# A hybrid decoder trunk on one core: the last expert group's sums go from PSUM into x, and the squares are summed before the meeting

## The edit

For the last group, VectorE takes the sums from PSUM, multiplies them with gate2 and adds them to x at once (`last_sums`). What the seven groups before have gathered in `moe.y` is scaled and added to x during the last group, ahead of that group's products of gate and up. TensorE sums the squares right behind its own last `slot_sums`, before the meeting. The output leaves in two transfers of four chunks each.

```diff
--- before.py
+++ after.py
@@ -367,7 +367,7 @@
 
         GROUPS = NE // GE
         SPARSE = dict(picks=7, gather_mm=21, gathered_kept=7, weighted_picks=8, spread_turned=8, spread_copied=8, gate_act=16,
-                      hidden=16, hidden_turned=16, hidden_kept=16, slot_out_copied=16, slot_sum_mm=64, down_added=64, moe_step=30)
+                      hidden=16, hidden_turned=16, hidden_kept=16, slot_out_copied=16, slot_sum_mm=64, down_added=64, moe_step=33)
         m = {n: ctx.enter_context(nc.semaphore(n)) for n in SPARSE}
 
         dsem = {n: ctx.enter_context(nc.semaphore("dense_" + n)) for n in
@@ -571,9 +571,6 @@
                             for k in range(KT8):
                                 add_squares(0, k)
                     mod_turn(11)
-                else:
-                    for k in range(KT8):
-                        add_squares(2 * l, k)
                 pe.wait_ge(loads, l * LOADS + LOADS_A)
                 for k in range(KT8):
                     pe.wait_ge(sem["h_done"], 2 * KT8 * l + k + 1)
@@ -1102,10 +1099,6 @@
                         pe.wait_ge(dsem["down_mm"], 8 * u + 8)
                         pe.sem_inc(used, 4)
 
-            def final():
-                for k in range(KT8):
-                    add_squares(2 * DEPTH, k)
-
             meet(pe)
             for l in range(DEPTH):
                 stage_a(l)
@@ -1135,8 +1128,9 @@
                     for g in range(GROUPS):
                         group(l, g)
                     slot_sums(GROUPS * l + GROUPS - 1, range(8))
+                for k in range(KT8):
+                    add_squares(2 * l + 2, k)
                 meet(pe)
-            final()
             meet(pe)
 
 
@@ -1967,6 +1961,9 @@
                     picks(l, g + 1)
                 if g:
                     slot_sums(G - 1)
+                if g == GROUPS - 1:
+                    dve.wait_ge(m["down_added"], 8 * G)
+                    step(dve, add_moe(l))
                 for pair, n_up in enumerate((8, 16)):
                     dve.wait_ge(m["gate_act"], 2 * G + pair + 1)
                     dve.wait_ge(used, 6 * NE * l + 6 * GE * g + n_up)
@@ -1991,13 +1988,27 @@
                         dve.wait_ge(dsem["down_mm"], 8 * u + d + 1)
                         tt(Mo.y[:, d, :], Mo.y[:, d, :], PS[:, 4 + d % 4, 0:T], A_).then_inc(dsem["down_added"], 1)
 
-            def add_moe(l, k):
-
-                y, modT, tmp = moe.y[:, k, :], mods[l], rr[:, 0:64]
-                c(stt(xT[:, k, 0:SEQ], y[:, 0:SEQ], modT[:, 40 + k, 0:1], xT[:, k, 0:SEQ], M_, A_))
-                c(tt(tmp.rearrange("p (b i) -> p b i", b=DB), y[:, SEQ:T].rearrange("p (b i) -> p b i", b=DB), spread(modT[:, 40 + k, 1:9], 2, 8), M_))
-                tt(xT[:, k, SEQ:T], xT[:, k, SEQ:T], tmp, A_).then_inc(sem["x_ready"], 1)
-                dve.wait_ge(sem["x_ready"], KT8 * l + k + 1)
+            def add_moe(l):
+
+                modT, tmp = mods[l], v3(rv, 0, KT8, NS)
+                step(dve, tt(tmp.rearrange("p k (b i) -> p k b i", b=DB), moe.y[:, :, SEQ:T].rearrange("p k (b i) -> p k b i", b=DB),
+                             spread(modT[:, 40:48, 1:9], 3, 8), M_))
+                step(dve, tt(xT[:, :, SEQ:T], xT[:, :, SEQ:T], tmp, A_))
+                for k in range(KT8):
+                    i = stt(xT[:, k, 0:SEQ], moe.y[:, k, 0:SEQ], modT[:, 40 + k, 0:1], xT[:, k, 0:SEQ], M_, A_)
+                return i
+
+            def last_sums(l):
+
+                G, modT = GROUPS * l + GROUPS - 1, mods[l]
+                for d in range(8):
+                    o, tmp = PS[:, 6 + d % 2, 0:T], rr[:, NS * (d % 2):NS * (d % 2) + NS]
+                    dve.wait_ge(m["slot_sum_mm"], 8 * G + d + 1)
+                    stt(xT[:, d, 0:SEQ], o[:, 0:SEQ], modT[:, 40 + d, 0:1], xT[:, d, 0:SEQ], M_, A_)
+                    tt(tmp.rearrange("p (b i) -> p b i", b=DB), o[:, SEQ:T].rearrange("p (b i) -> p b i", b=DB),
+                       spread(modT[:, 40 + d, 1:9], 2, 8), M_).then_inc(m["down_added"], 1)
+                    dve.wait_ge(m["down_added"], 8 * G + d + 1)
+                    tt(xT[:, d, SEQ:T], xT[:, d, SEQ:T], tmp, A_).then_inc(sem["x_ready"], 1)
 
             def final():
                 row_scales(2 * DEPTH, 4 * DEPTH)
@@ -2028,16 +2039,16 @@
                     with dve.Fori(0, NE // 4) as it:
                         dense_group(it)
                         barrier(dve)
+                    own[dve] = outside
+                    add_moe(l).then_inc(sem["x_ready"], KT8)
                 with dve.Else():
                     own[dve] = [m["moe_step"], SPARSE["moe_step"] * l]
                     for g in range(GROUPS):
                         group(l, g)
-                    slot_sums(GROUPS * l + GROUPS - 1)
-
-                    dve.wait_ge(m["down_added"], 8 * GROUPS * (l + 1))
+                    last_sums(l)
+                    dve.sem_inc(sem["dve_step"], 2)
                 own[dve] = outside
-                for k in range(KT8):
-                    add_moe(l, k)
+                dve.wait_ge(sem["x_ready"], KT8 * (l + 1))
                 meet(dve)
             final()
             meet(dve)
@@ -2084,9 +2095,11 @@
                 pool.wait_ge(outputs, l * OUTS + OUTS)
 
             def final():
-                pool.wait_ge(sem["h_scaled"], 2 * DEPTH * KT8 + KT8)
-                dma(y, mT_[:, :], outputs)
-                pool.wait_ge(outputs, DEPTH * OUTS + 16)
+                for half in range(2):
+                    pool.wait_ge(sem["h_scaled"], 2 * DEPTH * KT8 + 4 * half + 4)
+                    cs = slice(4 * T * half, 4 * T * half + 4 * T)
+                    dma(y[:, cs], mT_[:, cs], outputs)
+                pool.wait_ge(outputs, DEPTH * OUTS + 32)
 
             pre()
             meet(pool)
```

## What the kernel has to compute

```python
def block(x, c, pos, p, cache):
    mod = (jax.nn.silu(c) @ p['w_ada'] + p['b_ada'])[:, None, :]
    shift1, scale1, gate1, shift2, scale2, gate2 = jnp.split(mod, 6, axis=-1)
    h = rmsnorm(x, p['g_norm1']) * (1.0 + scale1) + shift1
    mixed, new_state = token_mixing(h, pos, p, cache)
    x = x + gate1 * mixed
    h = rmsnorm(x, p['g_norm2']) * (1.0 + scale2) + shift2
    x = x + gate2 * hier_moe(h, ...)   # top 1 of 4 groups, then top 2 of its 8 SwiGLU experts
    return x, new_state
...
    y_prompt = rmsnorm(xp, g_final)
    y_sample = rmsnorm(xs, g_final)
```

## Baseline

| | |
|---|---|
| time before, median of 3 runs | 2113.04 us (2104.05 to 2121.15) |
| the profiled execution's own time | 2108.11 us |
| its span | 2106.3 us |
| granted TensorE clock, mean | 0.931 of full speed |
| PE busy | 1872.1 us (89%) |
| DVE busy | 555.9 us (26%) |
| ACT busy | 368.5 us (17%) |
| the chain that ended last | PE 75%, SPq 10%, DMA 6%, DVE 4%, issue 3% |

### Profiler output for the unedited kernel

The page is one execution under the profiler, slowest core; times in us unless marked ns, Lnnn a source line. Parts: engine busy times, 40 slices in busy tenths (PEclk is TensorE's granted clock), DMA queues, the critical chain, the costliest instruction groups (busy, mean ns, idle before and its releaser), DMA issues.

```text
span 2106.3 us, 24153 instructions
## 1 busy us (share of the span) xinstructions
PE 1872.1 (89%) x9680; PEld 953.8 (45%) x9680; DVE 555.9 (26%) x1246; ACT 368.5 (17%) x673; POOL 35.3 (2%) x59
## 2 busy tenths in 40 slices
PE   4799667898999999999969994778799999999995
PEld 2477534454444444444436772334444444444442
DVE  0164355533001111011035543554300111101103
ACT  1121134312111010110113102433101101111011
POOL 0000100000000000000000001000000000000000
PEclk9899789889699999999989996989879999999998
DMA  9622389939699999999952208984439999999991
GB/s 399 262 101 71 117 323 342 347 143 365 252 417 375 400 376 382 370 384 392 376 204 80 80 18 295 342 324 185 160 143 416 371 402 375 376 379 369 403 380 82
DMA packets 111863, 609.74 MB, mean 289 GB/s; under 512 B 13219, under 2 KB 15524, under 8 KB 49922
## 3 DMA queue, kind: packets, MB, share of 16 engines
q1 hardware_dynamic: 108690, 595.77, 71.7%
q0 software_dynamic: 3056, 12.35, 1.8%
HBM read 602.26 MB, written 5.81 MB: 289 GB/s over the span
## 4 chain that ended last, share of the span: by engine, by line
PE 75%; SPq 10%; DMA 6%; DVE 4%; issue 3%; ACT 1%; POOL 1%; DVEq 0%; POOLq 0%; ACTq 0%; PEldq 0%
PE PS L1013 31%; PE PS L980 11%; PE PS L591 10%; PE PS L992 7%; SPq L467 5%; SPq L457 4%; PE PS L927 3%; DMA ring<-in_w_ada 3%; PE PS L523 2%; PE PS L549 1%; PE PS L535 1%; DMA ring<-in_w_down 1%; SPq L490 1%; DMA ring<-in_pool_kv 1%; DVE big L1480 1%
## 5 line engine op out<-in xcount | busy, mean ns | idle before, releaser
L1013 PE MATMUL PS<-ring,big 128*64 128x512 f32 x3072 | 680.3, 597 | 6.6 <-ACT big L1152 6.0
L1013 PEld LDWEIGHTS PS<-ring,big 128*64 128x64 f32 x3072 | 214.6, 137 | 427.1 <-issue 418.1
L1152 ACT ACTIVATE big<-PS 128x512 f32<-128x512 f32 (+8 forms) x202 | 145.7, 731 | 1122.1 <-PE PS L1013 394.1
L1480 DVE TENSOR_TENSOR big<-big,PS 128x320 f32<-128x320 f32 (+4 forms) x172 | 88.1, 519 | 741.2 <-PE PS L992 429.0
L980 PE MATMUL PS<-big 128*128 128x256 f32 (+1 forms) x768 | 239.3, 443 | 2.9 <-DVE big L1930 2.2
L591 PE MATMUL PS<-mT,ring 128*128 128x320 f32 x768 | 216.3, 441 | 0.0
L980 PEld LDWEIGHTS PS<-big 128*128 128x128 f32 (+1 forms) x768 | 135.4, 203 | 103.1 <-issue 91.2
L591 PEld LDWEIGHTS PS<-mT,ring 128*128 128x128 f32 x768 | 146.8, 193 | 63.3 <-issue 6.2
L992 PE MATMUL PS<-big 128*128 128x320 f32 x512 | 145.8, 438 | 2.2 <-ACT big L1152 2.2
L992 PEld LDWEIGHTS PS<-big 128*128 128x128 f32 x512 | 94.8, 190 | 62.5 <-issue 22.7
L523 PE MATMUL PS<-cst,big 128*128 128x128 f32 (+4 forms) x472 | 80.5, 296 | 10.5 <-DVEq L389 9.4
(11 more groups left out here) (287 smaller groups left out, 1229.5 us busy)
## 6 DMA issues: line engine op xcount, KB each, us to landing
ring<-in_w_gate SPq DMA_DIRECT2D x128, 1024.0 KB, 9.5
ring<-in_w_up SPq DMA_DIRECT2D x128, 1024.0 KB, 8.7
ring<-in_w_down SPq DMA_DIRECT2D x128, 1024.0 KB, 7.7
ring<-in_pool_kv SPq DMA_DIRECT2D x256, 256.0 KB, 8.7
ring<-in_w_ada SPq DMA_DIRECT2D x48, 1024.0 KB, 14.0
big<-in_windows SPq DMA_DIRECT2D x16, 2432.0 KB, 8.5
ring<-in_w_in SPq DMA_DIRECT2D x24, 1024.0 KB, 7.2
ring<-in_w_out SPq DMA_DIRECT2D x8, 1024.0 KB, 8.6
```

The lines of the kernel that those rows point to most:

```text
L1013: i = mm(PS[SLOTS * x:SLOTS * x + SLOTS, out_bank + half, :], stationary(k, x), w, start=(k == 0), stop=(k == steps - 1))
L1152: return nc.scalar.activation(out, in_, ACT.Copy)
L1480: return V.tensor_tensor(out, a, b, op)
```

## A guess before measuring

The prediction took the chain at both ends of the expert stage, with nothing beside it, as the bound. Gaps 18.7 us and output 1.6 us gave 20.3: 2113.0 - 20.3 = 2092.7, stated as 2092.5 us, 8 times in 10 between 2082 and 2103.

## On the chip

The edit saved 1.4% of the run time.

| | before | after |
|---|---|---|
| time, median | 2116.78 us (2104.05 to 2127.82, 13 runs) | 2086.53 us (2077.68 to 2101.06, 13 runs) |
| ratio, 95% interval | | 0.9864 (0.984 to 0.9887) |
| profiled execution, span | 2106.3 us | 2085.2 us |
| granted TensorE clock, mean | 0.931 | 0.926 |

The account below looks back on a forecast made before the run.

Parts of the forecast that it names:

- Both gaps go: At the expert stage's end in both layers, TensorE's 9.6 us waits vanish; net of what is given back, 18.7 us saved.
- VectorE keeps pace with the slot sums: Last slot sums: VectorE needs about 1.04 us a chunk against TensorE's 1.11 us, so it does not fall behind.
- The early addition of the seven groups fits ahead of the product of gate and up: Last group: the addition takes some 5.2 us before the first pair's product, about 1.6 us stay, nothing is lost.
- The output in two halves is worth 1.6 us: Kernel's end: half of the 5.6 us output goes ahead of the last four chunks, saving an estimated 1.6 us.
- The sums of squares only move: Both layers' ends: the squares follow the slot sums directly; the forecast's sum counted no saving from shorter squares.
- Within 1% a little likelier than faster by more: Whole kernel: chance 0.51 for within 1%, 0.47 for faster by over 1%, 0.02 for slower by over 1%.
- The granted clock could fall and make the kernel slower: Whole kernel, strongest slower case: mean clock 0.91 in place of 0.931 adds some 36 us, ending at 2129 us.

## Review

### Why the prediction was right, and the term it lacked

The main cause of the gain: at the end of both expert stages TensorE used to stand still for 9.6 us, while VectorE walked eight chunks of x through the addition (three instructions and 1.04 us a chunk), ScalarE squared the last one and the engines met. The changed kernel has no such gap: the sums of squares begin where the last slot sums end. Counted from the start of those sums to the norm's first instruction, layer 0's end went from 25.9 to 13.8 us and layer 1's from 25.5 to 13.3 us. With 1.55 us at the output that is 26 us: 18.7 of idle TensorE (two gaps less what is given back), 5.7 of squares that no longer run at the low clock, 1.55 of output. The measured gain is 24 to 34 us (ratio 0.9864, 0.984 to 0.9887).

The forecast of 2092.5 us had 2086.53 inside its range of 2082 to 2103, but its saving of 20.3 us lies below the measured interval: the mechanism was right, and one term, the squares, was mis-sized. With that term put right the sum gives 2087 us. That this meets 2086.53 so closely is luck: the forecast started from a median of 2113.04 us (3 runs), 13 runs of the same kernel gave 2116.78, and between the two medians of 13 runs the gain is 30 us.

Point by point:

- *Both gaps go, 9.6 us each, less 0.5 us for the meeting behind them: 18.7 us.* Right: the two ends shrank by 24.4 us, of which 5.7 are the shorter squares. The 0.5 us all fell to layer 0, where the norm begins 0.57 us behind the squares and not 0.04; in layer 1 it is 0.1 us in both. With only the squares put back behind the meeting, 22.9 of the 26 us were kept; with only the squares moved ahead and the walk left, 12.4 us were gained. The walk was the larger part, and the two overlap.
- *VectorE keeps pace with the slot sums.* Right: it starts a chunk every 1.08 us and waits 0.20 us for TensorE before each but the first, though it now reads PSUM.
- *The early addition of the seven groups fits ahead of the product of gate and up, with 1.6 us to spare.* Right: it took 4.7 us and not the 5.2 of the estimate, and the product was ready 1.95 us before TensorE turned it.
- *The output in two halves is worth 1.6 us.* Right: 13.24 us became 11.69 from the norm to the end, and one transfer in the changed kernel gave 13.23 again. Of the transfers themselves, 1280 KB took 4.8 us from issue to landing and 640 KB 3.3 us, so by these two rows, as an estimate, some 1.8 us belong to no byte. The Trainium skill, page "DMA: Bandwidth & Descriptors", section "Anatomy of one DMA — SWDGE (gpsimd) path", puts the fixed part of such a transfer at about 2.0 us, to which the time of the bytes is added. The two rows agree with it within 0.2 us.
- *The sums of squares only move.* This is the mis-sized term: they were carried along at the 6.9 and 7.4 us that they took in the kernel before, and took 4.3 us, which is 5.7 us less in the two layers together. By the granted clock they had run mostly at 1.2 GHz, because TensorE had been idle for 9.6 us, in which the clock fell; after the change TensorE comes to them straight from the slot sums, at 2.4 GHz. With nothing else altered than 16 products of constants in the gap of the kernel before, the squares took 4.6 us and the ends shrank by 5.1 us. The sum should have been 26 us and not 20.3, 2087 us from the same start. The kernel before's granted clock of 0.50 in the squares' first 4 us would have told it, had it been read. The Trainium skill, page "TensorE: Matmul & The Clock Gate", Part 1, section "What's actually happening", has it as a rule: the low clock is the resting state, work releases it and idleness brings it back. The traces agree: 0.50 behind the 9.6 us of idleness, 1.00 where there was none.
- *Within 1% a little likelier than faster by more.* The point lay at 0.97% and the measured gain is 1.36%; the missing 5.7 us separate the two, as far as the traces show: 26 us are 1.23%. The other 3 us between 26 and the middle of the measured interval are inside its width and were seen in no stretch.
- *The granted clock could fall and make the kernel slower.* It did not fall because of the change: over 13 runs of the changed kernel its mean lay between 0.919 and 0.937 with a median of 0.931, over 19 runs of the kernel before between 0.916 and 0.932 with a median of 0.922. The profiled execution of the changed kernel did have the lower mean, 0.926 against 0.931, and the stretch between its layers' ends was 7.6 us longer. But the same code took 969.80 us there in the kernel with one output transfer, so no run shows this to be an effect of the change.

A little is given back: layer 1's first products (16 instructions of 128x320 behind the norm, which begin at a granted clock of 0.50 in both, after more than 8 us without TensorE work) took 7.33 us in the changed kernel and 6.40 in the one before. In six traces the three kernels in which VectorE still walks over x behind the slot sums have 6.0 to 6.4 us and the three without that walk 6.9 to 7.3, so some 0.8 us seem to belong to the change; why was not tried, and with one trace of each it is not shown.

### What to carry to other kernels

Removing an idle gap of TensorE is worth more than its length when the work behind it ran at the low clock: read the granted clock of the instructions that follow the gap, and add what they get back. Two edits that shorten the same serial stretch are to be priced together; at the two layers' ends the squares moved ahead were worth 12 us alone, VectorE's sums straight into x 21, both together 24. Effects of a few microseconds in a program that varies by over 20 from run to run are found in the stretch where they arise, measured from one fixed event to another, not in the whole time.

### What the runs showed of the hardware that was not expected

- Behind a gap of 9.6 us the granted clock was 0.50 (1.2 GHz) when the work resumed; gaps of 1.0 and 1.5 us left it at 1.00 (2.4 GHz). The 16 instructions of 128x320 in float32 took 4.3 to 4.6 us at the high clock, and 6.9 to 7.4 us where the first of them, for over half of that time, ran at the low one.
- With TensorE working 0.81 us in every 1.04 us, behind a gap of 2.3 us, the granted clock stayed at 1.00 in one layer. In the other it fell to 0.50 two chunks later (from 2082.55 us) and was back at 1.00 for the last two chunks, from 2086.70. The windows of that kernel (squares ahead, walk left), layer 0 and then layer 1:

```profile
1082.78:1086.90 4.12, 3.22 (x8) 1.18 (x8) 3.73 (x12) 1.88 (x4) 0.00 (x0) 1.00 0.00 0
1086.90:1091.00 4.10, 3.22 (x8) 1.19 (x8) 2.35 (x9) 1.41 (x3) 0.00 (x0) 1.00 0.00 0
...
2080.50:2084.00 3.50, 3.03 (x7) 1.48 (x8) 3.15 (x11) 1.41 (x3) 0.00 (x0) 0.76 0.00 0
2084.00:2088.60 4.60, 4.14 (x10) 1.63 (x9) 2.87 (x10) 1.88 (x4) 0.00 (x0) 0.81 0.00 0
```

  The lower clock cost nothing there: the last chunk of squares began 18.48 us behind the start of the slot sums in both layers, at VectorE's pace. What decides between the two was not tried.
- The same TensorE work between the two layers' ends took from 968.3 to 981.2 us in six executions. Of the 12.9 us between the fastest (the kernel before) and the slowest (the same with the gap filled), 8.7 arise in the first 150 us, and the granted clock goes with them. In the last part of those 150 us, from the second `rv<-PS` of 128x320 to the first of 128x640, TensorE is busy without a break in all six. That part took 46.7 to 46.8 us in three executions, with a mean granted clock of 0.93, and 49.9 us in the three others, with 0.86, so more of the same work ran at 1.2 GHz there. The changed kernel had the one and the changed kernel with one output transfer the other. What makes the clock lower in one execution than in the next was not tried.
